# Rope halves of the second mixer exchanged on VectorE, compression sums in two PSUM banks, key blocks copied on GpSimd

## What was changed

VectorE's `stream_shuffle` with a table of 32 lanes takes the place of the permutation matmul, so that TensorE has no part in the rope. The four operations of a rope on VectorE follow one another, each waiting for the one before. The two compression sums lie in banks 6 and 7, and TensorE's wait for the first sum to be read goes. The eight copies of the key blocks pass from ScalarE to GpSimd. VectorE's addition to the key blocks moves behind the fourth rope and behind the low half of the next slab; that to the value blocks stays in front of the fourth rope. The permutations are no longer loaded.

```diff
-        B7 = NROPE + 2
+        B7 = 2
+        SWAP = [(r + ROT_N // 2) % ROT_N if r < ROT_N else r for r in range(32)]
...
-            return bank[6][:, i * P:(i + 1) * P]
+            return bank[7 - i][:, 0:P]
...
-        def pe_perm(pe, l, r):
-
-            n = NROPE * l + r
-            pe.wait_ge(lin2[r % 2], 8 * l + RAW_AT[r])
-            pe.wait_ge(bank7_free, B7 * l + r + 1)
-            if n == 0:
-                pe.wait_ge(rope_in, 16)
-            w = T if r == 2 else 2 * T
-            raw_ = rope_raw[r % 2]
-            pe.matmul(bank[7][:, 0:w], perm_n, raw_[:, 0:w // T, :], start=True, stop=True).then_inc(perm_done, 1)
...
-                if 3 <= i:
-                    pe_perm(pe, l, i - 3)
...
-            pe_perm(pe, l, 3)
             pe.wait_ge(small_out, vt + 1)
...
-            pe.wait_ge(ctok_in, 2 * l + 1)
+            pe.wait_ge(bank7_free, B7 * l + 1)
             cmp_hidden(0)
...
-            pe.wait_ge(bank7_free, B7 * l + NROPE + 1)
+            pe.wait_ge(bank7_free, B7 * l + 1)
...
-        def act_blocks(act, l, i):
-
-            if i == 0:
-                act.wait_ge(rope_done, NROPE * l + 3)
+        def block_views(i):
+
             src = (kc, vc)[i].rearrange("p (c s q) -> p q s c", s=8, q=2)
             o = x_f[i][:, :, 0:KVH * N_CMP].rearrange("p s (g c) -> p s g c", g=KVH)
-            for par in range(2):
-                for g in range(KVH):
-                    for half in range(2):
-                        ins = act.copy(o[64 * par:64 * par + 64, 8 * half:8 * half + 8, g, :],
-                                       src[64 * g:64 * g + 64, par, :, half:half + N_CMP])
-            ins.then_inc(x_blocks, 1)
+            return [(o[64 * par:64 * par + 64, 8 * half:8 * half + 8, g, :],
+                     src[64 * g:64 * g + 64, par, :, half:half + N_CMP])
+                    for par in range(2) for g in range(KVH) for half in range(2)]
+
+        def act_value_blocks(act):
+
+            for dst, src in block_views(1):
+                ins = act.copy(dst, src)
+            ins.then_inc(v_blocked, 1)
...
+            pool.wait_ge(rope_done, NROPE * l + 3)
+            for dst, src in block_views(0):
+                ins = pool.tensor_copy(dst, src)
+            ins.then_inc(k_blocked, 1)
...
-                    act_blocks(act, l, 1)
...
-                    act_blocks(act, l, 0)
...
             link = lambda ins: chain(dve, dve_n, dve_chain, ins)
             o = (q_n[:, 0:2, :], q_n[:, 2:4, :], kc.rearrange("p (a t) -> p a t", a=1), ksw)[r]
             bc = lambda t_: t_.rearrange("p (a t) -> p a t", a=1).to_broadcast([P, w, T])
-            dve.wait_ge(perm_done, n + 1)
-            dve.tensor_tensor(rope_tmp[:, 0:w, :], two(bank[7])[:, 0:w, :], bc(sin_n), ALU.mult).then_inc(bank7_free, 1)
+            if n == 0:
+                dve.wait_ge(rope_in, 16)
+            dve.wait_ge(lin2[r % 2], 8 * l + RAW_AT[r])
+            tmp_ = rope_tmp[:, 0:w, :]
+            link(dve.stream_shuffle(tmp_, rope_raw[r % 2][:, 0:w, :], SWAP))
+            link(dve.tensor_tensor(tmp_, tmp_, bc(sin_n), ALU.mult))
             link(dve.tensor_tensor(o, rope_raw[r % 2][:, 0:w, :], bc(cos_n), ALU.mult))
-            dve.wait_ge(bank7_free, B7 * l + r + 2)
-            dve.tensor_tensor(o, o, rope_tmp[:, 0:w, :], ALU.add).then_inc(rope_done, 1)
+            dve.tensor_tensor(o, o, tmp_, ALU.add).then_inc(rope_done, 1)
             dve.wait_ge(rope_done, n + 1)
+
+        def dve_blocks(dve, l, c):
+
+            pe_rows = vec2[:, l, ROW2[("cmp_pe_k", "cmp_pe_v")[c]]:ROW2[("cmp_pe_k", "cmp_pe_v")[c]] + 16]
+            x3 = x_f[c][:, :, 0:KVH * N_CMP]
+            dve.memset(x_f[c][:, :, KVH * N_CMP:], 0.0)
+            dve.tensor_tensor(x3, x3, pe_rows.rearrange("p (s o) -> p s o", o=1).to_broadcast([P, 16, 2 * N_CMP]),
+                              ALU.add).then_inc(x_sum, 1)
...
-            for i in range(7):
-                if i < 6:
-                    dve_split(dve, n0 + i + 3)
+            for i in range(6):
+                dve_split(dve, n0 + i + 3)
                 if i == 1:
                     idx, tb = norms[("q", l)]
                     norm_dve(dve, idx, tb, 2, v2(l, "q_norm_g"), lambda k: cq[:, k, :],
@@ -2554,19 +2549,15 @@
                     idx, tb = norms[("kv", l)]
                     norm_dve(dve, idx, tb, 1, v2(l, "kv_norm_g"), lambda k: ckv,
                              lambda k: ckh[:, :], lambda k: ckl[:, :])
-                if 3 <= i < 6:
+                if 3 <= i:
                     dve_rope(dve, l, i - 3)
-                if i >= 5:
-
-                    c = 6 - i
-                    dve.wait_ge(x_blocks, 2 * l + 2 - c)
-                    pe_rows = vec2[:, l, ROW2[("cmp_pe_k", "cmp_pe_v")[c]]:ROW2[("cmp_pe_k", "cmp_pe_v")[c]] + 16]
-                    x3 = x_f[c][:, :, 0:KVH * N_CMP]
-                    dve.memset(x_f[c][:, :, KVH * N_CMP:], 0.0)
-                    dve.tensor_tensor(x3, x3, pe_rows.rearrange("p (s o) -> p s o", o=1).to_broadcast([P, 16, 2 * N_CMP]),
-                                      ALU.add).then_inc(x_sum, 1)
+                if i == 5:
+                    dve.wait_ge(v_blocked, l + 1)
+                    dve_blocks(dve, l, 1)
             dve_rope(dve, l, 3)
             dve_split(dve, where[("uq", l)] + 2)
+            dve.wait_ge(k_blocked, l + 1)
+            dve_blocks(dve, l, 0)
             r, rot = slice(HD, QK_M), slice(QK_M, P)
             for b in range(4):
                 dve.wait_ge(m_read, 4 * l + b + 1)
```

More of the change, by code:

```diff
@@ L88, in rope @@
         c, s = np.ones((rows, T), np.float32), np.zeros((rows, T), np.float32)
-        perm = np.zeros((rows, rows), np.float32)
         half = rot // 2
@@ L95, in rope @@
             s[a + half:a + rot] = sin.T
[L96 to L101, removed]
+        return c, s
+    cn, sn = rope(ROT_N, P, (0, HD))
+    cm, sm = rope(ROPE_M, P, (0, HD))
     sm[QK_M:] = sm[HD:QK_M]
     steps = np.broadcast_to(np.arange(T, dtype=np.float32), (P, T))
-    return np.concatenate([cn, sn, cm, sm, pn, pm, steps], axis=1)
+    return np.concatenate([cn, sn, cm, sm, steps], axis=1)
 def plan():
@@ L1179, in steps_and_c @@
         def steps_and_c(sp):
-            sp.dma_start(steps_t[:, :], a["shape_tables"][:, 4 * T + 2 * P:]).then_inc(ssm_in, 16)
+            sp.dma_start(steps_t[:, :], a["shape_tables"][:, 4 * T:]).then_inc(ssm_in, 16)
             for i, nm in enumerate(("C_re", "C_im")):
@@ L2013, in hybrid_ssm_attention_kernel @@
         cos_n, sin_n, cos_m, sin_m = (tables[:, i * T:(i + 1) * T] for i in range(4))
-        perm_n, perm_m = tables[:, 4 * T:4 * T + P], tables[:, 4 * T + P:4 * T + 2 * P]
         q_n = shared[:, 0:1024].rearrange("p (h t) -> p h t", h=HPG)
@@ L2042, in hybrid_ssm_attention_kernel @@
         kpe_rot = small[HD:QK_M, 768:1024]
-        (rope_in, perm_done, rope_done, m_read, m_sined, m_roped, km_k, km_pe, x_blocks, x_sum, chid_in, w2_done, ctok_in, ctok_t, w2_read, cs_done, cs_shift, cs_exp, cs_ready, ct_done, ct_taken, a_done, max_done, exp_done, p_ready, t_done, t_taken, o_done, o2_half, o2_taken, bank7_free, tok_done, out_dve, out_done) = mk(
-            "rope_in", "perm_done", "rope_done", "m_read", "m_sined", "m_roped", "km_k", "km_pe", "x_blocks", "x_sum", "chid_in", "w2_done", "ctok_in", "ctok_t", "w2_read", "cs_done", "cs_shift", "cs_exp", "cs_ready", "ct_done", "ct_taken", "a_done", "max_done", "exp_done", "p_ready", "t_done", "t_taken", "o_done", "o2_half", "o2_taken", "bank7_free", "tok_done", "out_dve", "out_done")
+        (rope_in, rope_done, m_read, m_sined, m_roped, km_k, km_pe, k_blocked, v_blocked, x_sum, chid_in, w2_done, ctok_in, ctok_t, w2_read, cs_done, cs_shift, cs_exp, cs_ready, ct_done, ct_taken, a_done, max_done, exp_done, p_ready, t_done, t_taken, o_done, o2_half, o2_taken, bank7_free, tok_done, out_dve, out_done) = mk(
+            "rope_in", "rope_done", "m_read", "m_sined", "m_roped", "km_k", "km_pe", "k_blocked", "v_blocked", "x_sum", "chid_in", "w2_done", "ctok_in", "ctok_t", "w2_read", "cs_done", "cs_shift", "cs_exp", "cs_ready", "ct_done", "ct_taken", "a_done", "max_done", "exp_done", "p_ready", "t_done", "t_taken", "o_done", "o2_half", "o2_taken", "bank7_free", "tok_done", "out_dve", "out_done")
         lin2 = [sem("in_read0"), sem("in_read1")]
@@ L2091, in b2_sp @@
                 sp.wait_ge(y_done, ST)
-                sp.dma_start(tables[:, 0:4 * T + 2 * P], a["shape_tables"][:, 0:4 * T + 2 * P]).then_inc(rope_in, 16)
+                sp.dma_start(tables[:, 0:4 * T], a["shape_tables"][:, 0:4 * T]).then_inc(rope_in, 16)
             b2_ffn_sp(sp, l, "fa")
@@ L2402, in b2_act @@
                     act.wait_ge(lin2[0], 8 * l + 3)
-                    act_blocks(act, l, 1)
+                    act_value_blocks(act)
                 wait_used(act, n)
```

## The computation

```python
def apply_rope(x, cos, sin):
    x1, x2 = jnp.split(x, 2, axis=-1)
    c, s = cos[:, None, :], sin[:, None, :]
    return jnp.concatenate([x1 * c - x2 * s, x2 * c + x1 * s], -1).astype(x.dtype)

def partial_rope(x, cos, sin):        # NSA_ROT = 16 of 64 features
    return jnp.concatenate([apply_rope(x[..., :NSA_ROT], cos, sin), x[..., NSA_ROT:]], -1)

def compress(kv, pe, w1, b1, w2):     # blocks of 32 tokens, 16 apart: 15 blocks
    ...
    blk = kv[:, idx] + pe[:, None, :]
    blk = blk.transpose(0, 1, 3, 2, 4).reshape(B, n_cmp, G, L_CMP * D)
    return jax.nn.gelu(blk @ w1 + b1) @ w2
...
    qn = partial_rope(q_n.reshape(B, T, NSA_HEADS, NSA_HD), cos_n, sin_n)
    k_c = partial_rope(kvs[:, :, 0], cos_n, sin_n)
    k_s = partial_rope(kvs[:, :, 2], cos_n, sin_n)
    k_w = partial_rope(kvs[:, :, 4], cos_n, sin_n)
```

## Where the time went without the edit

| what | before |
|---|---|
| time, median of 3 runs | 1517.99 us (1517.74 to 1518.1) |
| profiled execution | 1518.79 us, span 1516.8 us |
| TensorE matmul busy | 1493.0 us, 98% of the span |
| VectorE busy | 1055.6 us, 70% |
| ScalarE busy | 808.1 us, 53% |
| GpSimd busy | 31.2 us, 2% |
| chain that ended last | TensorE 85%, VectorE 6%, ScalarE 2% |
| exchange matmuls (L2126) | 16 records in two layers, 591 ns at the median |
| TensorE's wait before them | 0.6 us in two waits, for VectorE (L2509) |

### One profiled run, no edit

One profiled execution on the slowest core, in us unless ns is written; L12 is line 12 of the kernel. 1 busy time (PEld: TensorE's weight loads), 2 busy tenths in 40 slices (PEclk: granted clock), 3 DMA queues, 4 the chain that ended last, 5 costly groups with the idle time before them and its releaser, 6 DMA issues.

```text
span 1516.8 us, 23712 instructions
## 1 busy us (share of the span) xinstructions
PE 1493.0 (98%) x9361; PEld 1309.9 (86%) x9361; DVE 1055.6 (70%) x1363; ACT 808.1 (53%) x1066; POOL 31.2 (2%) x58
## 2 busy tenths in 40 slices
PE   8999999999999999999999999999999999999998
PEld 7988988888888889998988888888889988888886
DVE  7999766667666576877766557666575866856566
ACT  7887553434444454766544445544445765544443
POOL 1011000000000001000000000000001000000000
PEclk9999999999999999999999999999999999999999
DMA  9423555557455675434645566365773525546652
GB/s 256 140 87 109 175 173 194 194 193 246 161 204 174 212 225 153 153 112 113 218 142 194 193 222 221 112 221 186 229 226 107 192 75 155 192 142 202 205 174 107
DMA packets 207019, 265.04 MB, mean 175 GB/s; under 512 B 14186, under 2 KB 176356, under 8 KB 206948
## 3 DMA queue, kind: packets, MB, share of 16 engines
q1 hardware_dynamic: 206884, 264.04, 53.5%
q10 hardware_dynamic: 64, 0.02, 0.0%
HBM read 262.99 MB, written 1.05 MB: 174 GB/s over the span
## 4 chain that ended last, share of the span: by engine, by line
PE 85%; DVE 6%; ACT 2%; issue 1%; DVEq 0%; ACTq 0%
PE bank L471 44%; PE bank L525 23%; PE bank L529 12%; PE bank L2136 2%; DVE wl L438 1%; PE bank L2150 1%; PE bank L2165 1%; ACT wh L431 1%; PE bank L886 1%; PE bank L2140 0%; DVE rstd L1028 0%; PE bank L2167 0%; PE bank L2173 0%; PE bank L2126 0%; DVE u_parts L960 0%
## 5 line engine op out<-in xcount | busy, mean ns | idle before, releaser
L438 DVE TENSOR_TENSOR wl<-raw,wh 128x2048 fp32r<-128x2048 f32 (+4 forms) x238 | 512.9, 2169 | 177.2 <-ACT wh L431 175.7
L431 ACT CAST wh<-raw 128x2048 fp32r<-128x2048 f32 (+4 forms) x238 | 428.2, 1812 | 108.2 <-PE bank L471 105.2
L525 PE MATMUL bank<-u_parts,wh 128*128 128x512 f32 x1520 | 380.0, 392 | 0.1
L525 PEld LDWEIGHTS bank<-u_parts,wh 128*128 128x128 f32 x1520 | 276.4, 189 | 52.4 <-issue 0.8
L471 PE MATMUL bank<-u_parts,wh 128*128 128x256 f32 (+1 forms) x1344 | 253.3, 289 | 1.7 <-DVE u_parts L981 0.9
L529 PEld LDWEIGHTS bank<-u_parts,wl 128*128 128x128 f32 x1520 | 207.3, 190 | 14.9
L471 PEld LDWEIGHTS bank<-u_parts,wh 128*128 128x128 f32 (+1 forms) x1344 | 209.2, 191 | 6.4 <-issue 3.8
L529 PE MATMUL bank<-u_parts,wl 128*128 128x256 f32 x1520 | 211.9, 282 | 0.0
L471 PE MATMUL bank<-u_parts,wl 128*128 128x256 f32 (+1 forms) x672 | 190.2, 283 | 0.0
L471 PE MATMUL bank<-wh,hh 128*128 128x512 f32 x440 | 172.2, 391 | 0.5
L471 PE MATMUL bank<-wl,hh 128*128 128x512 f32 x440 | 171.8, 390 | 0.0
(11 more groups left out here) (378 smaller groups left out, 1781.4 us busy)
## 6 DMA issues: line engine op xcount, KB each, us to landing
raw<-ffn_wg SPq DMA_DIRECT2D x44, 1024.0 KB, 5.1
raw<-ffn_wu SPq DMA_DIRECT2D x44, 1024.0 KB, 5.1
raw<-ffn_wd SPq DMA_DIRECT2D x44, 1024.0 KB, 4.9
raw<-w_ff SPq DMA_DIRECT2D x32, 1024.0 KB, 5.2
raw<-w_in SPq DMA_DIRECT2D x28, 1024.0 KB, 5.8
raw<-w_out SPq DMA_DIRECT2D x12, 1024.0 KB, 4.9
raw<-w_gate SPq DMA_DIRECT2D x8, 1024.0 KB, 5.7
raw<-w_in SPq DMA_DIRECT2D x16, 512.0 KB, 7.0
```

The source lines that it names most:

```text
L431: ins = act.copy(dst, src)
L438: ins = dve.tensor_tensor(dst, src, upper.bitcast(F32), ALU.subtract)
L525: return pe.matmul(two(bank[b + f]), slab_view(wh, slot, KD, WCOLS)[:, k, f * P:(f + 1) * P], u_parts[:, k, :, :], start=k == 0, stop=Fals ...
```

## Timing with the edit

The edit hardly moved the run time (+0.45%).

The kernel became slower: 1525.0 us (1524.57 to 1526.04, 5 runs) against 1518.1 us (1517.74 to 1518.97), a ratio of 1.0045 with a 95% interval of 1.0034 to 1.0056. The profiled execution took 1526.04 us, the longest of the five; the loss by the medians is 6.9 us.

The account below looks back on a forecast made before the run. The prediction took TensorE to bound the mixer, but VectorE's chain to replace the nearly 7 us of removed matmuls before the key sums: +0.2 us a layer, +0.4 us in all, giving 1518.4 us, between 1515.0 and 1522.0.

Parts of the forecast that it names:

- where the time of the removed matmuls goes: Before the key sums: TensorE loses 3.3 us a layer, comes some 3 us earlier, waits until 0.2 us later than before.
- The sum for VectorE alone: VectorE up to the key addition: loses 4.56 us idle, gains 2.9 us of work, ends 1.7 us earlier, near 631.4.
- the price of the shuffle: VectorE's four ropes: a shuffle lasts like a same-shape multiplication, 0.69 or 0.42 us, plus about 0.1 us a rope; 2.9 us.
- eight copies on GpSimd "would just fit": GpSimd after the third rope: eight copies, each under 0.73 us, start near 625 and have until about 630.7.
- from there TensorE has the same work at the same times: TensorE from the key sums on: work and times unchanged, so only +0.2 us a layer, +0.4 us in all.
- The stated way to slower: Key blocks: strided GpSimd copies at 1.1 us each hold the key addition back by 3 us a layer, 1524 us.

## Review

### Why the prediction was wrong

**The main cause.** The change takes some 3.3 us of exchange matmuls a layer (an estimate from the starts before) off TensorE, and puts VectorE's addition to the key blocks last in its order, behind a low half of 2.35 us during which GpSimd cannot finish the copies that the addition needs. TensorE comes early, waits 4.13 us in each layer for the addition, starts the key sums 1.66 us later than it used to, and comes out of the wait at half clock (granted clock 0.50). Of the 6.9 us by which the kernel got slower, 4.0 us go when TensorE is kept busy through the wait with superfluous matmuls (1521.28 us against 1518.41 us); the other 2.9 us are the lateness (the traces give 4.3 and 3.3 us for the two). The place of the addition weighs more than the engine of the copies: with only the addition put in front of the low half the changed kernel goes from 1525.0 to 1518.76 us, with only the copies put back on ScalarE to 1522.66 us. With both, all else of the change kept, it takes 1514.75 us against 1518.41 us.

**Right: where the time of the removed matmuls goes.** The prediction said that VectorE's chain would take TensorE's place in front of the key sums, and that TensorE would come some 3 us early and wait. It does: it comes 2.7 us early and waits. The sum for VectorE alone was nearly right too: it put the end of the key addition near 631.4 us of the first layer. With the copies taken from GpSimd the addition ended at 631.75, in an execution that ran 0.26 us behind the changed kernel's before that point (its third rope ended at 625.28 against 625.02); less these 0.26 us that is 631.5. TensorE then began the key sums 0.15 us after the addition's end, which the sum left out. So even there the key sums were late by some 0.6 us a layer, not by the 0.2 us forecast.

**Right: the price of the shuffle.** It was taken to be as long as a multiplication of its shape, with 0.8 us more for a rope. It is 0.74 us long for 512 elements beside 0.69 us for a multiplication, and the first rope rose from 2.04 us (613.95 to 615.99) to 2.95 us (613.78 to 616.73), 0.9 us more. The Trainium skill, "VectorE: DVE Perf Modes", section "The perf-mode tier table", lists the shuffle among the operations without a faster mode; the trace agrees, with these 0.74 us.

**Wrong: eight copies on GpSimd "would just fit".** They were taken to need less than 0.73 us each and to be ready by 630.7. One copy beside VectorE's low half took 2.35 us, and all eight lasted until 631.83. The copies also lengthened the fourth rope's multiplications and addition, from 0.69 us with the copies on ScalarE to between 0.76 and 0.84 us. The addition ended at 632.52, not at 631.4. Without GpSimd beside VectorE that is 1.0 us less in each layer (631.5, above), about 2 of the 2.9 us of lateness. The step left out that the two engines get in each other's way: with the low half out of the way the longest copy took 0.87 us. The Trainium skill, "SBUF — State Buffer", section "SBUF: two separate sides", says that VectorE's operations with two SBUF inputs and GpSimd's that read SBUF share a port pair which one of them holds for a whole instruction. The trace agrees for the low half: the 2.35 us copy ended 0.25 us after it.

**Wrong: "from there TensorE has the same work at the same times".** This is the step that cost most. From the start of the key sums on, the prediction let TensorE run as before; it counted the wait itself as free, since only the start of the key sums counts. But the granted clock was 0.50 after the wait, for some 3.3 us in one layer and 6 us in the other, and the same matmuls came 0.21 us apart in place of 0.12. That made 4.0 of the 6.9 us.

**The stated way to slower** gave nearly the measured time, 1524 us, by copies of 1.1 us each. It wasn't that: the median copy took 0.80 us, one was held up, and more of the loss came from the clock. That the figure lies so near is luck.

### What to carry to other kernels

Taking work off the engine that bounds a kernel pays only as far as its next input comes earlier too; find that input and put its producer ahead of work that is not yet due, here a low half that, begun 1.8 us later in one run (630.68 in place of 628.91 us), kept TensorE waiting nowhere. A wait that opens up on TensorE can cost more than its own length: here the half clock behind it cost more than the lateness. Before moving a copy to GpSimd, look at which operations of VectorE will run beside it.

### What the runs showed of the hardware

TensorE's clock fell in some waits and not in others of nearly the same length. It fell after 4.13 us of idle time in both layers. With the copies on ScalarE and the addition last it fell after 3.06 us in the second layer but not after 3.10 us in the first; with the copies on GpSimd and the addition early it fell after 2.26 us in the first layer but not after 2.25 us in the second. It held through 0.9 us. The fall did not always come with the first matmul: after the 2.26 us TensorE still worked at the full clock for some 1.5 us (matmuls of 256 columns 0.12 us apart), and only then at half (0.21 us apart). Once fallen, it stayed at 0.50 for about 3 us, once for 6, although TensorE was busy the whole time. What decides it in one wait and not the next was not tried.

GpSimd's copy of the same 64x120 elements took between 0.38 and 2.35 us, the longest beside VectorE's low half; the same copy took ScalarE 0.40 us at the median. The load of the shuffle's table of lanes took 0.01 us in the profile and cost nothing that shows.
